# Retention state in two buffers, its snapshots on ScalarE and the xi scaling on POOL, in a hybrid attention and retention layer

## The chip, the cores and the metric

The kernel runs on all 8 cores of one Trainium2 chip, one stream of the batch on each core, with no exchange between them. The metric is the device time in microseconds of the slowest core. Engines are named as in the profile: PE (TensorE), DVE (VectorE), ACT (ScalarE), POOL (GpSimd), SP (SyncE, which here only issues DMAs).

## The reference

One layer of a streaming encoder: RMSNorm, one input projection of 6144 columns, a differential attention branch (A), a retention branch (B), gates, output projections, residual. Each core has 2048 new tokens of a prompt and 64 tokens of a running stream. What the change touches is branch B, for 4 heads with keys and values of 128 and chunks of 64 tokens:

```python
s = jnp.einsum('bnthd,bnshd->bnhts', qc, kc) * d_intra
intra = jnp.einsum('bnhts,bnshe->bnthe', s, vc)
u = jnp.einsum('bnshd,bnshe,hs->nbhde', kc, vc, zeta)
decay_c = jnp.exp(CHUNK * log_g)[None, :, None, None]
def step(r, u_n):
    return decay_c * r + u_n, r
r_final, r_before = lax.scan(step, r0, u)
cross = jnp.einsum('bnthd,nbhde,ht->bnthe', qc, r_before, xi)
o = (intra + cross).reshape(B, T, H_B, DV_B)
```

The state r is 4 heads of 128x128 in fp32. It is updated once per chunk, and the state from before each chunk is needed for the cross term, where q is scaled by xi, which depends on the head and on the place in the chunk. The sample stream starts from a given state, the prompt from zero; both final states are outputs.

## The kernel before

The kernel has a norm and transpose stage, then branch A (attention; tiles t = 0 to 4), then branch B (the retention stage), then stage C (gates and output projections). A barrier stands between stages: the first instruction of every engine in the new stage waits for the last instruction of every engine and for all DMAs issued since the barrier before. Tile t = 0 is the 64 sample tokens, tiles 1 to 4 are 512 prompt tokens each.

Every operation is recorded by `P.op(engine, ...)` with names (keys) of what it reads and writes. Each engine runs its operations in the order in which they were recorded, and waits on semaphores for the writers of what it reads, and for the readers and writers of what it overwrites. A key is a whole name: `qbT` is one key for all four heads, and so is `qbxT`. Line 53 and line 58 of the kernel are the helper's lines for named and for lambda operations, so most instructions show one of these two; line 167 is that of the semaphore waits.

The retention stage begins at line 874. Per tile (line 901 on), in the recorded order:

1. Per block of 128 tokens, two token-major projections of 8 matmuls each (lines 907 to 922): k scaled to `kb_tm` and v to `vb_tm` by ACT, and v times zeta to `zv_tm` by DVE.
2. `stepA_chunk` 0 to 3 (line 942): four small matmuls each, the update product u of a chunk, into PSUM banks 4 to 7. Then one DVE copy of the state `r32` as bf16 into `rst` for chunk 0.
3. For each head h: `fm_head(h)` (line 923), three feature-major projections of 8 matmuls each into four rotating banks: q (ACT copies it to `qbT`, DVE multiplies it by xi into `qbxT`), k (ACT scales it into `kbT`), z (ACT takes a tanh, DVE makes the gate product `szbT` from it). After it, for h of 1 and 2, `stepA_chunk` for chunks 4 to 7, which needs banks whose u has been read. Then `stepB_chunk` for chunks 2h and 2h+1 (line 951), on DVE: multiply the state by the decay, add u from PSUM, copy the state as bf16 into `rst` for the next chunk (not after the last).
4. `stepC1` and `stepC2` for each head (lines 962 and 988): scores, the mask multiply by `Dtab` on DVE, intra and cross products, then a mean of squares, Ln, Exp, and two DVE products into `obT`.

In the tile t = 1, the sample's final state is stored by SP (`r_s`) and `r32` is cleared (lines 904 to 906). In the tile t = 4, behind `fm_head(3)`, POOL issues the four loads of stage C's columns of `w_in` into `W` (`load_w(4096)`, line 1011); each waits until the matmuls that read the same quarter of `W` are done. POOL has nothing else to do in the retention stage but four weight loads at its start. After the tiles the prompt's final state is stored (line 1024), and the barrier ahead of stage C follows (line 1028).

Of the kernel before, what the change touches and what calls it, by code (L numbers as in the profile page):

```python
# [6 lines left out]
F32 = mybir.dt.float32  # L7
BF = mybir.dt.bfloat16
AF = mybir.ActivationFunctionType
ALU = mybir.AluOpType  # L10
# [266 lines left out]
def _build_program(stop_at, nc_holder):  # L277
    nc = bass.Bass("TRN2", target_bir_lowering=False)
    P = Prog(nc)
# [18 lines left out]
    st = din("st", [4, 128, 128])  # L298
# [21 lines left out]
    r_p = dout("r_p", [4, 128, 128])  # L320
    k_s = dout("k_s", [NS, 512])
    v_s = dout("v_s", [NS, 512])
    r_s = dout("r_s", [4, 128, 128])

    def sb(name, shape, dt):
        return nc.alloc_sbuf_tensor(name, list(shape), dt)
# [12 lines left out]
    xi = sb("xi", [128, 4, 64], F32)  # L339
# [8 lines left out]
    lamt = sb("lamt", [128, 4, 64], F32)  # L348
    lams = sb("lams", [128, 4], F32)
    r32 = sb("r32", [128, 4, 128], F32)  # L350
    ssx = sb("ssx", [128, 17], F32)
    rsx = sb("rsx", [128, 17], F32)
    kT_s = sb("kT_s", [128, 4, NS], BF)
# [14 lines left out]
    banks = [psall[:, i * 512:(i + 1) * 512] for i in range(8)]  # L368
# [14 lines left out]
    def pk(b):  # L383
        return "ps%d" % b
# [16 lines left out]
    def dma(eng, out, in_, reads=(), writes=()):  # L401
        P.op(eng, lambda e: e.dma_start(out=out, in_=in_), reads=reads, writes=writes, dma=True)
# [11 lines left out]
    for i in range(4):  # L414
# [9 lines left out]
         reads=["bgh"], writes=["bgh"])  # L424
    P.op("dve", lambda e: e.tensor_scalar(out=qkg[:, 1:2], in0=qkg[:, 1:2], scalar1=8.0, scalar2=None, op0=ALU.mult),
         reads=["qkg"], writes=["qkg"])
    P.op("dve", lambda e: e.tensor_scalar(out=gsub[:], in0=gsub[:], scalar1=(1.0 - LAM_INIT) * 0.5, scalar2=None,
                                          op0=ALU.mult), reads=["gsub"], writes=["gsub"])
    for j in range(1, 8):
        P.op("dve", lambda e, j=j: e.tensor_copy(out=gkbc8[:, j, :], in_=gkbc8[:, 0, :]), reads=["gkbc8"],  # L430
             writes=["gkbc8_%d" % j])
    P.op("dve", lambda e: e.tensor_scalar(out=gkbc8[:].rearrange("p a b -> p (a b)"),
                                          in0=gkbc8[:].rearrange("p a b -> p (a b)"), scalar1=8.0, scalar2=None,
                                          op0=ALU.mult), reads=["gkbc8"] + ["gkbc8_%d" % j for j in range(1, 8)],
         writes=["gkbc8"])
    P.op("dve", lambda e: e.tensor_tensor(out=lamt[:, 0, :], in0=lamt[:, 0, :], in1=lamt[:, 1, :], op=ALU.mult),
         reads=["lamt"], writes=["lamt"])
    P.op("dve", lambda e: e.tensor_tensor(out=lamt[:, 2, :], in0=lamt[:, 2, :], in1=lamt[:, 3, :], op=ALU.mult),
         reads=["lamt"], writes=["lamt"])
    P.op("dve", lambda e: e.tensor_reduce(out=lams[:, 0:1], in_=lamt[:, 0, :], axis=AX.X, op=ALU.add),  # L440
         reads=["lamt"], writes=["lams0"])
    P.op("dve", lambda e: e.tensor_reduce(out=lams[:, 1:2], in_=lamt[:, 2, :], axis=AX.X, op=ALU.add),
         reads=["lamt"], writes=["lams1"])
    P.op("act", lambda e: e.activation(out=lams[:, 2:4], in_=lams[:, 0:2], func=AF.Exp), reads=["lams0", "lams1"],
         writes=["lams2"])
    P.op("dve", lambda e: e.tensor_tensor(out=neglam[:], in0=lams[:, 3:4], in1=lams[:, 2:3], op=ALU.subtract),
         reads=["lams2"], writes=["neglam"])
    P.op("dve", lambda e: e.tensor_scalar(out=neglam[:], in0=neglam[:], scalar1=-LAM_INIT, scalar2=None, op0=ALU.add),
         reads=["neglam"], writes=["neglam"])
# [6 lines left out]
    def load_w(col0):  # L456
        for g in range(4):
# [12 lines left out]
         reads=["gbc"], writes=["gbc"])  # L470
    p0_pending = []
    for b in range(17):
# [3 lines left out]
        src = x_s if b == 0 else x_p[(b - 1) * 128:b * 128, :]  # L476
# [3 lines left out]
             reads=["xin%d" % (b % 4)], writes=["junk", "ssx%d" % b])  # L480
        P.op("act", lambda e, nt=nt, b=b: e.activation(out=rsx[0:nt, b:b + 1], in_=ssx[0:nt, b:b + 1], func=AF.Ln,
                                                      bias=epscol[0:nt, 2:3], scale=1.0),
             reads=["ssx%d" % b, "epscol"], writes=["rsxa%d" % b])
# [3 lines left out]
            out=xb[0:nt, :], in0=xi_[0:nt, :], scalar=rsx[0:nt, b:b + 1], in1=gbc[0:nt, :], op0=ALU.mult,  # L487
# [5 lines left out]
        for kc in range(8):  # L493
            P.op("pe", lambda e, pst=pst, xb=xb, nt=nt, kc=kc: e.transpose(
                out=pst[:, kc * 128:kc * 128 + nt], in_=xb[0:nt, kc * 128:(kc + 1) * 128], identity=ident[0:nt, 0:nt]),
                reads=["xnb%d" % (b % 4), "ident"], writes=[pk(bk)])
# [294 lines left out]
    for t in range(5):  # L791
        tc0, nq, blks = tile_info(t)
# [100 lines left out]
    gto = talloc("gto", 512, F32)  # L893
    KSC = 128.0 ** -0.5

    dma("sp", r32[:], st.rearrange("h d e -> d h e"), writes=["r32"])
    for h in range(4):
        P.op("dve", "memset", writes=["decbc"], ap=decbc[:, h, :], constant=DECAY[h])
    sdc = [0]
# [1 line left out]
    for t in range(5):  # L901
        tc0, nq, blks = tile_info(t)
        nch = nq // 64
        if t == 1:
            dma("sp", r_s.rearrange("h d e -> d h e"), r32[:], reads=["r32"])
            P.op("dve", "memset", writes=["r32"], ap=r32[:].rearrange("p h e -> p (h e)"), constant=0.0)
        for bi, b in enumerate(blks):
            c0, nt = blk_info(b)
            bk_ = gbank()
# [13 lines left out]
        def fm_head(h):  # L923
            bq = gbank()
            mm_fm(bq, tc0, nq, 0 + 128 * h, "W0")
            P.op("act", lambda e, bq=bq, h=h: e.activation(out=qbT[:, h, 0:nq], in_=banks[bq][:, 0:nq], func=AF.Copy),
                 reads=[pk(bq)], writes=["qbT"])
            P.op("dve", lambda e, bq=bq, h=h: e.tensor_tensor(
                out=qbxT[:, h, 0:nq].rearrange("p (n c) -> p n c", c=64),
                in0=banks[bq][:, 0:nq].rearrange("p (n c) -> p n c", c=64),  # L930
                in1=xi[:, h, :].unsqueeze(1).to_broadcast([128, nch, 64]), op=ALU.mult),
                reads=[pk(bq), "xi"], writes=["qbxT"])
            bk_ = gbank()
            mm_fm(bk_, tc0, nq, 512 + 128 * h, "W1")
            P.op("act", lambda e, bk_=bk_, h=h: e.mul(out=kbT[:, h, 0:nq], in_=banks[bk_][:, 0:nq], mul=KSC), reads=[pk(bk_)],
                 writes=["kbT"])
            bz = gbank()
            mm_fm(bz, tc0, nq, 1536 + 128 * h, "W3")
            silu_fm(bz, nq, szbT[:, h, 0:nq], "szbT", h)
# [9 lines left out]
                     rhs=zv_tm[64 * cc:64 * cc + 64, bi, h * 128:(h + 1) * 128], start=True, stop=True)  # L949

        def stepB_chunk(ci):
            r32f = r32[:].rearrange("p h e -> p (h e)")
            ub = 4 + ci % 4
            P.op("dve", "tensor_tensor", reads=["r32", "decbc"], writes=["r32"], out=r32f, in0=r32f,
                 in1=decbc[:].rearrange("p h e -> p (h e)"), op=ALU.mult)
            P.op("dve", "tensor_tensor", reads=["r32", pk(ub)], writes=["r32"], out=r32f, in0=r32f,
                 in1=banks[ub][:, 0:512], op=ALU.add)
            if ci + 1 < nch:
                P.op("dve", "tensor_copy", reads=["r32"], writes=["rst_%d" % (ci + 1)], out=rst[:, :, ci + 1, :],
                     in_=r32[:])  # L960

        def stepC1(h):
            ob = 2 + (h % 2)
# [40 lines left out]

        for ci in range(min(4, nch)):
            stepA_chunk(ci)
        P.op("dve", "tensor_copy", reads=["r32"], writes=["rst_0"], out=rst[:, :, 0, :], in_=r32[:])
        for h in range(4):
            fm_head(h)
            if t == 4 and h == 3:  # L1010
# [9 lines left out]
        for h in range(4):  # L1020
            if h + 1 < 4:
                stepC1(h + 1)
            stepC2(h)
    dma("sp", r_p.rearrange("h d e -> d h e"), r32[:], reads=["r32"])
    OBT_ALL = ["obT%d_%d" % (t, h) for t in range(5) for h in range(4)]

    ckpt("B")
# [124 lines left out]
```

How the kernel before makes its waits and increments, by code:

```python
        def run_engine(ename, eng, final=False):  # L161
            waited = {}
            def wait(n, v):
                if v <= 0 or waited.get(n, 0) >= v:
                    return
                eng.wait_ge(sems[n], v)
                waited[n] = v
            for o in by_eng[ename]:
                need = {}
                for d in o["rdeps"]:
                    n, v = ops[d]["sig"]
                    if need.get(n, 0) < v:
                        need[n] = v
                if o["dma"]:
                    n, v = o["prev_same_sem"]
                    if need.get(n, 0) < v:
                        need[n] = v
                for n, v in need.items():
                    wait(n, v)
                ins = o["fn"](eng)
                if o["sig"] is not None:
                    n, v = o["sig"]
                    ins.then_inc(sems[n], 16 if o["dma"] else 1)
            if final:
                for n in names:
                    if n.startswith("dma"):
                        wait(n, final_counts[n])
```

## Time and profile before

| | |
|---|---|
| median of 2 runs | 1293.04 us (1292.05 to 1294.04) |
| profiled execution | 1294.95 us |
| its span, slowest core (core 2) | 1293.2 us |
| spans of the cores | 1280.9 to 1293.2 us |
| busy: PE, PE weight loads, DVE, ACT, POOL | 920.2, 424.6, 455.7, 511.1, 89.5 us |
| retention stage on core 2 | about 749 to 1041 us of the span |

The profile is of one execution. A row of a timeline has the start in us from the span's start, the us that it lasts, engine, line, operation, output and input, and in brackets the idle time before it with what ended it. Buffers that share one allocation show its name: `TMP` holds most tiles of the retention stage (`qbT`, `qbxT`, `rst` and others), `r` is the state, `psall` is PSUM. DVE's copy of the state to bf16 is called CAST.

### The profile page before, as it was taken

How to read it: one execution, taken by the hardware profiler on the slowest of the kernel's cores; microseconds unless marked ns; L12 is line 12 of the kernel's file. 1: busy time of each engine (PE TensorE's matmuls, PEld its weight loads, DVE VectorE, ACT ScalarE, POOL GpSimd, SP SyncE). 2: the span in 40 equal slices, each digit the busy share in tenths (PEclk: the TensorE clock that was granted, in tenths of full speed). 3: DMA queues.
4: the chain of work that ended last, by engine and by line, in shares of the span. 5: the costliest groups of instructions: out<-in, count | busy, mean ns of one | idle time of the engine just before them, and what ended most of it. 6: DMA issues, size and time to landing. Idle time of an engine off the chain costs nothing.

```text
span 1293.2 us, 16210 instructions; the slowest of 8 cores (1280.9 to 1293.2 us)
## 1 busy us (share of the span) xinstructions
PE 920.2 (71%) x5198; PEld 424.6 (33%) x5272; DVE 455.7 (35%) x719; ACT 511.1 (40%) x863; POOL 89.5 (7%) x90
## 2 busy tenths in 40 slices
PE   0257566774777688777877649394948589999995
PEld 0134344331332232223222224242423344444442
DVE  0561111444534363227032224535353632222232
ACT  0545444443445545654566533333333232112120
POOL 1010110000000000001000010000000112111120
PEclk9995555786787888889889869696978789999998
DMA  9868763100000010003700080000000730302213
GB/s 139 212 129 79 66 66 34 41 25 1 29 37 1 1 65 1 1 1 87 109 1 1 1 137 11 0 1 1 1 1 1 106 67 1 131 33 98 70 61 114
DMA packets 63234, 63.35 MB, mean 49 GB/s; under 512 B 36080, under 2 KB 50160, under 8 KB 63152
## 3 DMA queue, kind: packets, MB, share of 16 engines
q0 software_dynamic: 47776, 25.72, 16.2%
q1 hardware_dynamic: 15376, 36.59, 8.8%
q8 instruction: 45, 0.74, 0.2%
q14 instruction: 37, 0.30, 0.1%
HBM read 70.20 MB, written 17.83 MB: 68 GB/s over the span
## 4 chain that ended last, share of the span: by engine, by line
PE 54%; ACT 13%; DVE 10%; DMA 10%; issue 9%; another core or an unknown queue 1%; SPq 1%; POOL 1%; DVEq 0%; ACTq 0%; POOLq 0%
PE psall L58 32%; PE psall L53 22%; ACT TMP L53 10%; DVE TMP L53 6%; DMA KV<-cv 4%; DMA TMP<-x_p 4%; DVE TMP L58 2%; DMA lamt<-lamv 2%; DVE r L53 2%; ACT TMP L58 2%; ACT L53 1%; SPq L58 1%; ACT L58 1%; ACTq L167 0%
## 5 line engine op out<-in xcount | busy, mean ns | idle before, releaser
L53 PE MATMUL psall<-TMP,KV 128*128 128x64 bf16 (+8 forms) x1143 | 247.6, 320 | 109.9 <-ACT TMP L53 40.9
L53 ACT ACTIVATE TMP<-psall,btab 128x128 bf16<-128x128 f32 (+4 forms) x288 | 200.7, 708 | 160.9 <-PE psall L53 159.0
L58 PE MATMUL psall<-XNT,W 128*128 128x512 bf16 (+1 forms) x1255 | 247.2, 353 | 8.1 <-DVE obT L53 3.5
L53 PE MATMUL psall<-TMP,ones 128*128 128x64 bf16 (+4 forms) x611 | 179.7, 330 | 30.8 <-ACT TMP L53 24.0
L58 PE MATMUL psall<-W,XNT 128*128 128x512 bf16 (+1 forms) x665 | 170.0, 417 | 36.1 <-DVE TMP L53 17.2
L53 PEld LDWEIGHTS psall<-TMP,KV 64*128 64x128 bf16 (+1 forms) x1152 | 86.2, 103 | 271.0 <-issue 240.4
L58 PEld LDWEIGHTS psall<-XNT,W 128*128 128x128 bf16 x1280 | 111.7, 102 | 132.5 <-issue 19.2
L58 DVE SCALAR_TENSOR_TENSOR TMP<-TMP,psall 128x512 f32<-128x512 f32 (+3 forms) x120 | 70.2, 593 | 159.9 <-PE psall L58 87.4
L58 ACT ACTIVATE TMP<-psall,bgh 128x512 f32<-128x512 f32 (+1 forms) x80 | 48.3, 612 | 172.8 <-PE psall L58 170.5
L58 ACT ACTIVATE TMP<-psall 128x512 bf16<-128x512 f32 (+4 forms) x114 | 61.4, 544 | 132.4 <-PE psall L58 117.4
L58 PEld LDWEIGHTS psall<-W,XNT 128*128 128x128 bf16 (+1 forms) x680 | 71.5, 107 | 118.4 <-issue 55.4
L53 DVE TENSOR_TENSOR TMP<-TMP 128x512 f32<-128x512 f32 (+1 forms) x60 | 34.1, 597 | 182.7 <-ACT TMP L53 182.2
L53 PEld LDWEIGHTS psall<-TMP,ones 128*128 128x128 bf16 x624 | 65.4, 111 | 58.3 <-issue 44.8
L53 PE MATMUL psall<-TMP 64*128 64x128 bf16 (+4 forms) x400 | 34.1, 250 | 70.6 <-DVE TMP L53 44.3
L53 ACT ACTIVATE TMP<-TMP 128x8 f32<-128x8 f32 (+7 forms) x121 | 67.1, 555 | 40.0 <-DVE TMP L53 29.0
L53 DVE COPY TMP<-psall 128x1024 f32<-128x1024 f32 (+1 forms) x40 | 39.6, 1032 | 113.3 <-PE psall L53 113.3
L58 PE MATMUL psall<-ident,TMP 128*128 128x128 bf16 (+1 forms) x136 | 16.8, 302 | 67.8 <-DVE TMP L58 67.8
L58 PE MATMUL psall<-KV,TMP 128*128 128x512 bf16 (+1 forms) x266 | 59.9, 379 | 4.0 <-POOL TMP L58 3.7
L58 POOL TENSOR_TENSOR TMP<-TMP 128x512 bf16<-128x512 f32 (+1 forms) x40 | 43.0, 1077 | 210.2 <-DVE TMP L58 178.5
L53 ACT ACTIVATE TMP<-psall 128x512 f32<-128x512 f32 (+3 forms) x71 | 37.5, 566 | 46.8 <-PE psall L53 27.6
L53 DVE TENSOR_TENSOR TMP<-psall,TMP 128x512 f32<-128x512 f32 (+4 forms) x54 | 33.7, 651 | 56.7 <-ACT TMP L53 56.7
L53 ACT ACTIVATE TMP<-psall,epscol 128x512 f32<-128x512 f32 (+1 forms) x40 | 24.5, 612 | 73.7 <-PE psall L53 63.3
(78 smaller groups left out, 673.6 us busy)
## 6 DMA issues: line engine op xcount, KB each, us to landing
TMP<-x_p SPq DMA_DIRECT2D x32, 512.0 KB, 4.6
W<-w_in POOLq DMA_DIRECT2D x12, 1024.0 KB, 20.1
y_p<-TMP SPq DMA_DIRECT2D x16, 512.0 KB, 2.9
KV<-ck POOLq DMA_DIRECT2D x4, 1024.0 KB, 13.1
KV<-cv POOLq DMA_DIRECT2D x4, 1024.0 KB, 12.7
v_p<-TMP SPq DMA_DIRECT2D x16, 256.0 KB, 2.0
k_p<-TMP SPq DMA_DIRECT2D x16, 256.0 KB, 2.0
KV<-w_out POOLq DMA_DIRECT2D x2, 1024.0 KB, 25.4
```

Source lines behind the costliest of these rows:

```text
L53: fn = (lambda e, name=name, kw=kw: getattr(e, name)(**kw))
L58: fn = (lambda e, rname=rname, rargs=rargs, rkw=rkw: getattr(e, rname)(*rargs, **rkw))
```

## The change

The state gets a second buffer. Each `stepB_chunk` reads one and writes the other, and a variable that is flipped while the program is built tells which. Keys are `r32_0` and `r32_1`. The bf16 snapshot into `rst` behind each update (seven per 512-token tile) is made by ACT instead of DVE; the one for chunk 0 stays with DVE. The multiplication of q by xi is made by POOL instead of DVE, from `qbT` (bf16, in SBUF) instead of from the fp32 projection in PSUM. The store of the sample state reads one buffer while the other is cleared.

```diff
+    r32b = sb("r32b", [128, 4, 128], F32)
+    r32p = [r32, r32b]
+    rpar = [0]
...
         if t == 1:
-            dma("sp", r_s.rearrange("h d e -> d h e"), r32[:], reads=["r32"])
-            P.op("dve", "memset", writes=["r32"], ap=r32[:].rearrange("p h e -> p (h e)"), constant=0.0)
+            dma("sp", r_s.rearrange("h d e -> d h e"), r32p[rpar[0]][:], reads=["r32_%d" % rpar[0]])
+            rpar[0] ^= 1
+            P.op("dve", "memset", writes=["r32_%d" % rpar[0]], ap=r32p[rpar[0]][:].rearrange("p h e -> p (h e)"),
+                 constant=0.0)
...
-            P.op("dve", lambda e, bq=bq, h=h: e.tensor_tensor(
-                out=qbxT[:, h, 0:nq].rearrange("p (n c) -> p n c", c=64),
-                in0=banks[bq][:, 0:nq].rearrange("p (n c) -> p n c", c=64),
-                in1=xi[:, h, :].unsqueeze(1).to_broadcast([128, nch, 64]), op=ALU.mult),
-                reads=[pk(bq), "xi"], writes=["qbxT"])
+            P.op("pool", "tensor_tensor", reads=["qbT", "xi"], writes=["qbxT"],
+                 out=qbxT[:, h, 0:nq].rearrange("p (n c) -> p n c", c=64),
+                 in0=qbT[:, h, 0:nq].rearrange("p (n c) -> p n c", c=64),
+                 in1=xi[:, h, :].unsqueeze(1).to_broadcast([128, nch, 64]), op=ALU.mult)
...
         def stepB_chunk(ci):
-            r32f = r32[:].rearrange("p h e -> p (h e)")
+            src, dst = r32p[rpar[0]], r32p[1 - rpar[0]]
+            ks, kd = "r32_%d" % rpar[0], "r32_%d" % (1 - rpar[0])
+            rpar[0] ^= 1
             ub = 4 + ci % 4
-            P.op("dve", "tensor_tensor", reads=["r32", "decbc"], writes=["r32"], out=r32f, in0=r32f,
-                 in1=decbc[:].rearrange("p h e -> p (h e)"), op=ALU.mult)
-            P.op("dve", "tensor_tensor", reads=["r32", pk(ub)], writes=["r32"], out=r32f, in0=r32f,
-                 in1=banks[ub][:, 0:512], op=ALU.add)
+            P.op("dve", "tensor_tensor", reads=[ks, "decbc"], writes=[kd], out=dst[:].rearrange("p h e -> p (h e)"),
+                 in0=src[:].rearrange("p h e -> p (h e)"), in1=decbc[:].rearrange("p h e -> p (h e)"), op=ALU.mult)
+            P.op("dve", "tensor_tensor", reads=[kd, pk(ub)], writes=[kd], out=dst[:].rearrange("p h e -> p (h e)"),
+                 in0=dst[:].rearrange("p h e -> p (h e)"), in1=banks[ub][:, 0:512], op=ALU.add)
             if ci + 1 < nch:
-                P.op("dve", "tensor_copy", reads=["r32"], writes=["rst_%d" % (ci + 1)], out=rst[:, :, ci + 1, :],
-                     in_=r32[:])
+                P.op("act", "activation", reads=[kd], writes=["rst_%d" % (ci + 1)], out=rst[:, :, ci + 1, :],
+                     in_=dst[:], func=AF.Copy)
```

## Rows read from the trace of the kernel before

**Rows 1.** The page: the chain that ended last, its shares by engine.
```profile
PE 54%; ACT 13%; DVE 10%; DMA 10%; issue 9%; another core or an unknown queue 1%; SPq 1%; POOL 1%; DVEq 0%; ACTq 0%; POOLq 0%
```

**Rows 2.** Busy by stretch: us; PE, PEld, DVE, ACT, POOL busy; clock; DMA; GB/s.
```profile
840.00:906.90 66.90, 46.31 (x255) 22.07 (x260) 29.86 (x49) 21.71 (x34) 0.00 (x0) 0.78 0.00 1
...
857.30:880.20 22.90, 21.71 (x109) 9.73 (x110) 15.57 (x27) 7.75 (x13) 0.00 (x0) 1.00 0.00 1
880.20:886.00 5.80, 0.38 (x4) 0.24 (x4) 4.87 (x8) 0.60 (x1) 0.00 (x0) 0.74 0.00 0
```

**Rows 3.** Timeline of PE in tile 2.
```profile
868.89 0.38 PE L53 MATMUL psall<-TMP 64*128 64x128 bf16 x4 [0.91 <-DVE r L53]
...
886.03 1.44 PE L53 MATMUL psall<-TMP 128*128 128x128 bf16 x16 [4.82 <-DVE TMP L53]
```

**Rows 4.** Timeline of DVE, tile 2, and one cast in tile 4.
```profile
880.98 0.69 DVE L58 SCALAR_TENSOR_TENSOR TMP<-TMP,psall 128x512 bf16<-128x512 f32 x1 [0.29 <-ACT TMP L58]
881.58 0.68 DVE L53 TENSOR_TENSOR r<-r,TMP 128x512 f32<-128x512 f32 x1
882.37 0.69 DVE L53 TENSOR_TENSOR r<-r,psall 128x512 f32<-128x512 f32 x1
883.16 0.43 DVE L53 CAST TMP<-r 128x512 bf16<-128x512 f32 x1
883.69 0.69 DVE L53 TENSOR_TENSOR r<-r,TMP 128x512 f32<-128x512 f32 x1
884.49 0.69 DVE L53 TENSOR_TENSOR r<-r,psall 128x512 f32<-128x512 f32 x1
885.09 0.68 DVE L53 TENSOR_TENSOR TMP<-psall,Dtab 128x512 bf16<-128x512 f32 x1
...
1010.90 0.85 DVE L53 CAST TMP<-r 128x512 bf16<-128x512 f32 x1
```

**Rows 5.** Timeline of ACT: end of tile 1, tile 2, tile 4.
```profile
835.55 0.63 ACT L53 ACTIVATE TMP<-TMP 128x512 f32<-128x512 f32 x1
836.08 0.58 ACT L53 ACTIVATE TMP<-psall 128x512 bf16<-128x512 f32 x1
...
863.85 1.08 ACT L58 ACTIVATE TMP<-psall 128x512 f32<-128x512 f32 x2
...
880.28 0.60 ACT L58 ACTIVATE TMP<-psall 128x512 f32<-128x512 f32 x1 [1.13 <-PE psall L58]
...
997.21 1.08 ACT L58 ACTIVATE TMP<-psall 128x512 f32<-128x512 f32 x2
```

**Rows 6.** Timeline of DVE: clearing of the state, xi multiply.
```profile
774.41 0.48 DVE L53 MEMSET r<- 128x512 f32 x1 [0.44 <-DMA r_s<-r]
...
859.81 0.69 DVE L58 TENSOR_TENSOR TMP<-psall,xi 128x512 bf16<-128x512 f32 x1 [1.38 <-ACT TMP L58]
```

**Rows 7.** Groups of POOL by shape: count, busy us, mean ns, idle before.
```profile
L58 POOL TENSOR_TENSOR TMP<-TMP 128x512 bf16<-128x512 f32 x32 | 40.5, 1268 | 176.1 <-DVE TMP L58 176.1
L53 POOL TENSOR_TENSOR TMP<-TMP 128x512 bf16<-128x512 f32 x16 | 16.6, 1038 | 457.4 <-DVE TMP L53 407.5 <-PE psall L53 49.9
...
L58 POOL TENSOR_TENSOR TMP<-TMP 128x64 bf16<-128x64 f32 x8 | 2.5, 317 | 34.1 <-PE psall L58 31.7 <-DVE TMP L58 2.4
```

**Rows 8.** Timeline of POOL in tile 4.
```profile
1010.64 0.89 POOL L58 DMA_DIRECT2D W<-w_in  x1 [258.63 <-PE psall L58]
1012.49 2.74 POOL L58 DMA_DIRECT2D W<-w_in  x3 [0.96 <-PE psall L58]
```

**Rows 9.** Tile W on POOL, 990 to 1060: us from issue to landing.
```profile
DMA to landing us min/median/max: 11.2/19.5/26.1
```

**Rows 10.** Timeline of PE, first matmuls of stage C.
```profile
1041.53 1.01 PE L58 MATMUL psall<-XNT,W 128*128 128x64 bf16 x16 [3.49 <-DVE obT L53]
```

**Rows 11.** Timeline of PE, token-major projections of tiles 2 and 3.
```profile
839.95 16.67 PE L58 MATMUL psall<-W,XNT 128*128 128x512 bf16 x63 [2.56 <-DVE TMP L53]
...
906.93 15.61 PE L58 MATMUL psall<-W,XNT 128*128 128x512 bf16 x63 [2.44 <-DVE TMP L53]
```

More of the change, by code:

```diff
@@ L894, in _build_program @@
     KSC = 128.0 ** -0.5
-    dma("sp", r32[:], st.rearrange("h d e -> d h e"), writes=["r32"])
+    dma("sp", r32[:], st.rearrange("h d e -> d h e"), writes=["r32_0"])
     for h in range(4):
@@ L1006, in _build_program @@
             stepA_chunk(ci)
-        P.op("dve", "tensor_copy", reads=["r32"], writes=["rst_0"], out=rst[:, :, 0, :], in_=r32[:])
+        P.op("dve", "tensor_copy", reads=["r32_%d" % rpar[0]], writes=["rst_0"], out=rst[:, :, 0, :],
+             in_=r32p[rpar[0]][:])
         for h in range(4):
@@ L1023, in _build_program @@
             stepC2(h)
-    dma("sp", r_p.rearrange("h d e -> d h e"), r32[:], reads=["r32"])
+    dma("sp", r_p.rearrange("h d e -> d h e"), r32p[rpar[0]][:], reads=["r32_%d" % rpar[0]])
     OBT_ALL = ["obT%d_%d" % (t, h) for t in range(5) for h in range(4)]
```

## The prediction

> **What bounds the kernel now.** I first read the page's shares by engine: TensorE makes up 54% of the chain that ended last, ScalarE 13% and VectorE 10% [rows 1], so no engine bounds the kernel alone, and each stage must be read by itself. The change touches only the retention stage. It has a small tile of 64 tokens and four tiles of 512 that repeat one pattern. The busy table shows tile 2, 840.0 to 906.9 [rows 2], my model; inside it are three parts with different limits.
>
> First come eight token-major projections, on TensorE alone. Then, from 857.3 to 880.2, the four heads: TensorE is busy 21.7 of 22.9 us and VectorE 15.6 [rows 2]; this is where the changed instructions lie. Then the output part, a serial relay of matmul, mask, ScalarE and VectorE: in its first 5.8 us TensorE is busy 0.4 us while VectorE is busy 4.9, and the granted clock averages 0.74 there [rows 2].
>
> In the heads part two waits of TensorE lie on the chain. One is 0.91 us in front of the second update product of head 1, released by VectorE's state update [rows 3]. The other is 4.82 us in front of the first masked-score product, released by the mask multiply [rows 3]. The second is the one that sets the end: once head 3's tanh ends (880.88), VectorE runs the gate product, then update 6, its snapshot, update 7, and only then the mask of head 0 at 885.09 [rows 4]. So the tile's length hangs on **when the tanh of head 3 ends, plus VectorE's tail behind it**. The tanh of head 3 starts at 880.28 and that of head 0 at 863.85 [rows 5], 16.43 us for three heads, 5.48 each. That is TensorE's own pace: VectorE waits 0.29 us for the tanh, and ScalarE 1.13 us for TensorE [rows 4, 5]. The other three tiles repeat this within 0.1 us.
>
> **The change, part by part.**
>
> *Second state buffer.* It removes waits only where a reader held the buffer. VectorE wrote and read the one buffer itself, in order; the multiply still needs the last add. In the t = 1 step the clearing of the state waited 0.44 us for the store of the sample state [rows 6], while TensorE already ran the 63 projections, so its cover is some 15 us of matmuls: worth 0. With one buffer the next multiply would have to wait for ScalarE's snapshot; with two, it waits for the snapshot before that one, which is done by then: 0.
>
> *Snapshot from VectorE to ScalarE.* Seven per tile, 0.43 us each, with 0.53 us from its start to the next instruction [rows 4]. VectorE's tail loses the one between updates 6 and 7: the mask comes 0.53 us sooner after the tanh. The other VectorE savings shorten the 0.91 us stall, whose gain is covered by the next loss. For ScalarE's queue is in order, and the two snapshots of a head stand behind its tanh and **ahead of the next head's q copy, k scaling and tanh**. The second one waits for the whole VectorE chain of that head. Count from the end T of a tanh, by the starts in [rows 4]: gate product at T+0.10, multiply T+0.70, add T+1.49; the next multiply follows an add at 0.79, so T+2.28 (now 2.81, behind the snapshot), add T+3.07, ended T+3.76. ScalarE's second snapshot starts at T+3.85. A SBUF-sourced ScalarE instruction of this shape takes 0.63 us, its successor starts 0.53 after it [rows 5], so q copy at T+4.38. PSUM-sourced ones follow each other at 0.48 (two in 1.08, one being 0.60 long) [rows 5], so k at T+4.86, tanh at T+5.34, ended at **T+5.94**; with 0.53 for every step and 0.10 for the hand-over it is 6.05. I take 6.0. That is longer than TensorE's 5.48: a loop ScalarE, VectorE, ScalarE takes over as the bound of the heads.
>
> Three turns make 18.0 in place of 16.43, +1.57, less 0.53 of the tail: **+1.0 us per tile** (0.9 to 1.2). TensorE itself does not wait: four banks rotate, k of head 2 starts near 870.6 and needs the bank of head 1's q, read by T+5.0 = 869.4. The mask of head 0 moves from 885.09 to about 886.1. The snapshot between updates 6 and 7 runs while ScalarE has nothing until 887: 0.
>
> *xi scaling from VectorE to POOL.* VectorE loses 0.69 us per head, all of it in front of a gate product that now waits for ScalarE anyway: 0. POOL has two nearest rows, 1.27 us for two different fp32 inputs and 1.04 for one squared [rows 7]; neither has a bf16 or a repeated input. VectorE's own xi multiply with a repeated input costs what a plain one costs, 0.69 beside 0.69 [rows 4, 6], so I take 1.27 and keep 1.04 to 2.5 (twice). POOL starts at T+5.1 and ends at T+6.4. The next q copy must wait for POOL (one key covers all heads), at T+10.4: hidden, as long as POOL takes under 5.2 us. The head-3 product is ready some 3 us before the cross products at 887: hidden too.
>
> VectorE's state multiply has two SBUF inputs, as POOL's instruction has. The trace shows one instance of the two engines in each other's way: a VectorE cast took 0.85 us instead of 0.43 beside POOL's issue of a load [rows 4, 8]. The Trainium skill (SBUF — State Buffer, The single rule) says that VectorE and GpSimd share a port pair by an exclusive lock, and that a VectorE instruction with two SBUF inputs is blocked by a GpSimd one that reads SBUF. By my places the multiply starts at T+6.7, 0.3 us after POOL ends, so by that rule too the sum is unchanged; but the margin is thin.
>
> *The queue that the xi scaling is put into.* In the last tile POOL also issues the four loads of stage C's weights, in program order behind head 3's xi multiply. Today the first is issued at 1010.64, as soon as TensorE has read its slice, the next three from 1012.49 on [rows 8]; the last, two thirds into those 2.74 us at 1014.3, lands 26.1 us later, at 1040.4 [rows 9]. The barrier ahead of stage C waits for all four, and TensorE starts at 1041.53, released by VectorE's last obT product [rows 10] with a hand-over of 0.2 to 0.3 us: the loads have about **0.9 us of slack**. After the change the first load comes behind the tanh of head 2 (997.81 + 12.0 = 1009.8), the q copy (4.38 on, 0.60 long: 1014.8) and POOL's 1.27 plus 0.1: issued at about 1016.2, 5.6 us later. The landing goes to 1046.0 if the transfers set it from the first issue, to 1045.0 if the last issue counts (the four are then back to back, 1.0 us saved). I take 1045.5; TensorE starts at 1045.7 instead of 1041.53, +4.2, in place of that tile's +1.0. If all four landed 2 us sooner after their issue than now it would be +2, and that is this term's lower end.
>
> *Small tile.* One update, no snapshot, four xi multiplies that take POOL 0.32 each at 64 columns [rows 7]: 0, give or take 0.5, since each can hold a q copy by about its own length at most.
>
> **Sum:** 3 x 1.0 + 4.2 = +7.2 us. The profiled execution took 1294.95 us (span 1293.2), which makes 1302.2; it stood 1.9 above the median of 1293.04, so in terms of medians 1300.2. I say **1300**. The clock adds noise: the 63 projections at a tile's start took 16.67 us in tile 2 and 15.61 in tile 3 [rows 11], the same instructions; I read that as the granted clock coming back later in one than in the other. Four such starts can shift by 2 us either way together.
>
> **The rivals.**
>
> *Head loop stays TensorE's (not slower).* If ScalarE reached the next tanh within 5.48 us, each tile would gain the 0.53 of the tail and 0.5 of the stall: three tiles 1.05 each, 3.2 less. In the last the loads gate: issued behind q copy and POOL, 1.5 us later but back to back, they land 0.5 to 1.5 later against 0.9 of slack, so it keeps about nothing: 1290. For it: VectorE is at 15.6 of 22.9 us there. Against: the snapshot waits on an add that [rows 3] puts on the chain, and the order in the queue is fixed. 12%.
>
> *The loads do not gate.* Only 4 x 1.0: 1297. Against: 0.9 us of slack against 5.6. 12%.
>
> *POOL and VectorE collide.* If POOL's instruction takes over 1.6 us in this form, it runs into the state multiply. At 2.1 us the multiply is held 0.5 us for heads 1, 2 and 3: 1.5 more in each of three tiles, and in the last the loads come 1.0 + 0.8 later: 6.3 on top of 7.2, 1306 (1303 to 1310). The lock that the Trainium skill's page states would be its cause; the stretched cast is its only sign here. 12%.
>
> *POOL becomes the bound (slower than before by over 2%).* q copy, POOL and the key's wait close a ring of 0.6 + 0.1 + P + 0.1; it decides above P = 5.2 us. At P = 7.5 it is 8.3 against 6.0: 2.3 for each of three turns and once more for the cross products that wait for head 3's, 9.2 per tile, 37 in all, and the loads 6 later: 1343. Against: 1.27 is the longest row. 2%.
>
> *The moved work does not matter*, everything hidden, 1293: 4%.
>
> **How the numbers follow.** The forecast has 58%, its own range is 1296 to 1304. From 1291 to 1308 lie nearly all of it, the second rival and the last, most of the collision and half of the first: over eight in ten, the rest being there for terms that this leaves out. Over 2% (26 us, about what one can tell from no change) is reached only by the ring, or by a gain for which a tenth of the stage would have to vanish: faster 0.01, same 0.96, slower 0.03.
>
> **What would show it.** In the changed profile: tanh starts of heads 0 and 3 in a tile 18 us apart; ScalarE idle in front of the second snapshot, released by VectorE's add; VectorE idle over 1.5 us in front of each gate product; the mask of head 0 starting 3.7 us after the end of head 3's tanh (4.2 now); POOL's multiply at 1.3 us; the first weight load issued some 5 us later against TensorE's last q; TensorE's first matmul of stage C released by a DMA. It is wrong if the tanhs stay 16.5 apart (loop misread), if the state multiply takes over 0.8 us (lock), or if stage C is still released by VectorE.

## The result, and the profile after

The changed kernel takes 1301.33 us (median of 17 runs) against 1294.15 us for the kernel before on the same chips: ratio 1.0056, 95% interval 1.0036 to 1.0076, so 7.2 us more (4.7 to 9.8). Two later series beside the experiments gave 1.0058 (1.0040 to 1.0075) and 1.0077 (1.0049 to 1.0105). It is slower, clearly beyond the noise and far inside 2%. The medians are over all executions; those in which the cores of a die ran at a lower granted clock are left out of every ratio.

The page after, chain that ended last by engine, which answers to [rows 1]; then the line that shows where TensorE newly waits.

```profile
PE 50%; DMA 13%; ACT 13%; DVE 10%; issue 9%; another core or an unknown queue 1%; POOL 1%; SPq 1%; ACTq 0%; DVEq 0%; POOLq 0%
...
L58 PE MATMUL psall<-XNT,W 128*128 128x512 bf16 (+1 forms) x1255 | 244.1, 350 | 12.8 <-DMA W<-w_in 8.4
```

DMA has gone from 10% to 13% of the chain, and a weight load ends 8.4 us of TensorE's idle time, which no load did on the slowest core before. The two rows belong to different views: the first is a share of the chain, the second is idle time in front of one group of matmuls.

The timeline of ScalarE on the slowest core after (core 4), tile 2, the part that answers to [rows 5]: start, us, engine, line, operation, idle before and what ended it.

```profile
863.95 0.60 ACT L58 ACTIVATE TMP<-psall 128x512 f32<-128x512 f32 x1
866.82 0.63 ACT L53 ACTIVATE TMP<-r32b 128x512 bf16<-128x512 f32 x1 [2.28 <-DVE r32b L53]
868.41 0.63 ACT L53 ACTIVATE TMP<-r 128x512 bf16<-128x512 f32 x1 [0.96 <-DVE r L53]
868.95 1.55 ACT L58 ACTIVATE TMP<-psall 128x512 bf16<-128x512 f32 x3
872.85 0.63 ACT L53 ACTIVATE TMP<-r32b 128x512 bf16<-128x512 f32 x1 [2.35 <-DVE r32b L53]
874.43 0.63 ACT L53 ACTIVATE TMP<-r 128x512 bf16<-128x512 f32 x1 [0.96 <-DVE r L53]
874.97 1.55 ACT L58 ACTIVATE TMP<-psall 128x512 bf16<-128x512 f32 x3
...
880.92 1.55 ACT L58 ACTIVATE TMP<-psall 128x512 bf16<-128x512 f32 x3
```

The first row is head 0's tanh. ScalarE then stands idle for 2.28 and 0.96 us in front of the two snapshots, although head 1's q lies ready, and does q copy, k scaling and tanh back to back (1.55 us for three) only behind them. The pattern repeats every 6.0 us. The last row shown holds the tanh of head 3, which ends at 882.47.

VectorE's timeline of the same tile, which answers to [rows 4]:

```profile
882.58 0.69 DVE L58 SCALAR_TENSOR_TENSOR TMP<-TMP,psall 128x512 bf16<-128x512 f32 x1 [2.29 <-PE psall L53]
883.18 0.69 DVE L53 TENSOR_TENSOR r32b<-r,TMP 128x512 f32<-128x512 f32 x1
883.98 0.69 DVE L53 TENSOR_TENSOR r32b<-r32b,psall 128x512 f32<-128x512 f32 x1
884.76 0.69 DVE L53 TENSOR_TENSOR r<-r32b,TMP 128x512 f32<-128x512 f32 x1
885.56 0.69 DVE L53 TENSOR_TENSOR r<-r,psall 128x512 f32<-128x512 f32 x1
886.16 0.69 DVE L53 TENSOR_TENSOR TMP<-psall,Dtab 128x512 bf16<-128x512 f32 x1
```

VectorE waits 2.29 us for the tanh of the last head (0.29 before), and the mask stands 3.58 us behind the gate product instead of 4.11. The row names PE as the releaser, but what the gate product reads last is the tanh that ended at 882.47; TensorE had ended head 3's projections by 880.15.

TensorE in tile 2 and at the start of stage C (see [rows 3, 10]), then POOL in tile 4 (see [rows 8]), then the landing of its loads (see [rows 9]):

```profile
868.46 0.38 PE L53 MATMUL psall<-TMP 64*128 64x128 bf16 x4 [0.38 <-DVE r L53]
...
887.10 1.46 PE L53 MATMUL psall<-TMP 128*128 128x128 bf16 x16 [4.58 <-DVE TMP L53]
...
1050.64 1.01 PE L58 MATMUL psall<-XNT,W 128*128 128x64 bf16 x16 [8.42 <-DMA W<-w_in]
```

```profile
1018.14 1.16 POOL L53 TENSOR_TENSOR TMP<-TMP,xi 128x512 bf16<-128x512 bf16 x1 [4.74 <-ACT TMP L58]
1019.24 3.58 POOL L58 DMA_DIRECT2D W<-w_in  x4
```

```profile
DMA to landing us min/median/max: 12.9/21.5/28.4
```

VectorE's last product of the retention stage ended at 1045.43, and TensorE began stage C at 1050.64, 5.2 us later, released by the load. A load is the releaser on all eight cores, in this profile and in those of the two later series. The first row is the stall in front of head 1's second update product: 0.38 us where it was 0.91, as the prediction said of VectorE's savings.

Eight cores and several kernels together, means over the cores of one profiled execution of each kernel, in us. The last column alone comes from all executions. "To the stage" ends where POOL issues `w_oa`; "heads" is from the gate product of head 0 to that of head 3, "tail" from there to the mask; "start" is from the start of a tile's last product to the next tile's first zeta multiply; "four tiles" is from tile 1's first zeta multiply to the end of the last product; "wait" is from there to stage C's first matmul.

```
                     to the   heads  tail  start  four   wait   stage C  ratio to before
                     stage                        tiles
before               741.4    16.47  4.11  6.69   261.3  0.3    254.4    1
changed              739.9    17.90  3.59  7.20   266.3  3.7    252.5    1.0056
changed, 2nd series  739.7    17.90  3.59  7.20   266.2  3.7    251.8    1.0058
changed, 3rd series  739.5    17.90  3.59  7.23   266.4  3.6    250.8    1.0077
snapshots only       737.0    17.90  3.58  6.96   265.6  0.4    253.6    1.0004
the same again       740.9    17.90  3.58  6.93   265.6  0.3    254.2    1.0039
loads first          741.1    17.92  3.59  7.15   266.2  0.3    252.2    1.0025
the same again       738.7    17.90  3.58  7.20   266.2  0.3    252.9    1.0020
xi only              736.9    16.99  3.92  6.65   262.6  0.9    254.4    1.0000
one buffer           735.6    20.10  4.31  6.58   276.4  3.5    253.8    1.0096
xi twice             736.5    19.45  4.37  6.94   274.7  5.0    250.6    1.0123
late snapshots       734.9    16.18  3.65  6.47   257.5  1.8    254.9    0.9966
 + loads first       734.5    16.65  3.94  6.52   260.7  0.3    254.1    0.9976
 + xi on VectorE     738.5    15.94  3.64  5.93   254.4  0.6    251.9    0.9942
```

A multiply is "held" where it takes much longer than its usual time, because of the other engine's (see Xi only). Heads and tail differ by less than 0.1 us from core to core where no multiply is held; the wait differs more, from 1.7 to 5.8 us in the changed kernel. The time to the stage is untouched by any edit and still differs by 7 us in the mean and by some 15 from core to core; that is the noise of these comparisons. Differences of 2 to 3 us between two ratios are therefore not resolved, and where the text goes below that it goes by the stages in the traces.

### The profile page after: what moved, and what is told of

Its sections match the earlier page's. It is cut to its first block, busy times and chain, and to the rows that moved or that the text cites. A ratio compares the mean times of both kernels' runs of the same rounds, so it can differ in the third digit from the quotient of the medians.

```text
span 1302.2 us, 16210 instructions; the slowest of 8 cores (1282.5 to 1302.2 us)
## 1 busy us (share of the span) xinstructions
PE 917.8 (70%) x5198; PEld 424.4 (33%) x5272; DVE 433.2 (33%) x671; ACT 525.2 (40%) x891; POOL 109.6 (8%) x110
## 3 DMA queue, kind: packets, MB, share of 16 engines
q0 software_dynamic: 47776, 25.72, 16.3%
## 4 chain that ended last, share of the span: by engine, by line
PE 50%; DMA 13%; ACT 13%; DVE 10%; issue 9%; another core or an unknown queue 1%; POOL 1%; SPq 1%; ACTq 0%; DVEq 0%; POOLq 0%
PE psall L58 30%; PE psall L53 20%; ACT TMP L53 9%; DVE TMP L53 5%; DMA KV<-cv 5%; DMA TMP<-x_p 4%; DVE TMP L58 2%; ACT TMP L58 2%; DMA lamt<-lamv 2%; DMA W<-w_in 2%; DVE r32b L53 1%; DVE r L53 1%; DMA TMP<-x_s 1%; ACT L53 1%
## 5 line engine op out<-in xcount | busy, mean ns | idle before, releaser
L58 PE MATMUL psall<-XNT,W 128*128 128x512 bf16 (+1 forms) x1255 | 244.1, 350 | 12.8 <-DMA W<-w_in 8.4
L58 PE MATMUL psall<-W,XNT 128*128 128x512 bf16 (+1 forms) x665 | 171.4, 420 | 36.2 <-DVE TMP L53 17.2
L58 PEld LDWEIGHTS psall<-XNT,W 128*128 128x128 bf16 x1280 | 110.5, 101 | 135.2 <-issue 20.8
L58 PE MATMUL psall<-ident,TMP 128*128 128x128 bf16 (+1 forms) x136 | 16.8, 302 | 70.0 <-DVE TMP L58 70.0
L58 POOL TENSOR_TENSOR TMP<-TMP 128x512 bf16<-128x512 f32 (+1 forms) x40 | 42.9, 1076 | 211.4 <-DVE TMP L58 178.5
L53 POOL TENSOR_TENSOR TMP<-TMP 128x512 bf16<-128x512 f32 (+1 forms) x20 | 17.8, 888 | 507.0 <-DVE TMP L53 455.6
L53 PEld LDWEIGHTS psall<-TMP 128*128 128x128 bf16 (+2 forms) x400 | 26.1, 116 | 87.4 <-issue 86.8
```

Of the source, the lines that this page charges most:

```text
L53: fn = (lambda e, name=name, kw=kw: getattr(e, name)(**kw))
L58: fn = (lambda e, rname=rname, rargs=rargs, rkw=rkw: getattr(e, rname)(*rargs, **rkw))
```

## The experiments

Three theories stood against each other. A: the order in ScalarE's queue makes the heads' loop 6.0 us long. B: POOL's multiply delays the weight loads past the end of the stage. C, the rival: it is POOL's multiply that costs, by the waits around it or by shutting out VectorE.

**The changed kernel again, for comparison.**

> The changed kernel as it is, so that the others of this group have it on the same chip. Expected 1.005 to 1.006 times the kernel before; in each tile of 512 tokens 17.9 us from the first to the last tanh of the heads part, the mask 3.7 us behind the last one, and TensorE released into stage C by a weight load.

> The changed kernel once more, beside the next three. Ratio 1.0055 to 1.006.

Measured 1.0058 and 1.0077 (1.0049 to 1.0105), as in the table; the second median lies above what was expected, with 1.0055 to 1.006 inside its interval. Heads, tail and the release by a load are as expected.

**Snapshots only.** The xi scaling goes back to VectorE and PSUM.

```diff
-            P.op("pool", "tensor_tensor", reads=["qbT", "xi"], writes=["qbxT"],
+            P.op("dve", lambda e, bq=bq, h=h: e.tensor_tensor(
...
-                 in0=qbT[:, h, 0:nq].rearrange("p (n c) -> p n c", c=64),
+                in0=banks[bq][:, 0:nq].rearrange("p (n c) -> p n c", c=64),
```

> Two buffers and the snapshots on ScalarE, but the xi scaling back on VectorE. Theory (ScalarE's queue order closes the loop, the POOL multiply only delays the loads): tanh 0 to tanh 3 still 17.9 us, so +1.0 us per tile, and the loads are issued as soon as TensorE has read its slice, so stage C is released by VectorE again: +4 us, ratio 1.003. Rival (the POOL multiply and the wait of the next q copy for it make the loop long): tanhs 16.4 us apart, ratio 0.998.

1.0004 (0.9985 to 1.0022), where 1.003 was expected. The heads part is 17.90 us without any POOL work, which refutes C for the loop, and stage C is released by VectorE again, on seven of the eight cores. The ratio did not show the 4.3 us by which the four tiles are longer (265.6 against 261.3), so it was run again beside the next one:

> Two buffers and the snapshots on ScalarE, the xi scaling on VectorE, a second time. Its heads parts were 17.9 us as in the changed kernel and the loads did not gate, so the traces make it +0.9 us per tile, yet it was measured at 1.0004 where the kernel with the loads ahead, which has the same two properties, was at 1.0025. Theory (chance of the start and of the clock's return): the two come together, 1.001 to 1.003. Rival (the xi scaling on POOL costs about 2.5 us beyond the loads): snap_only stays at 1.000 and the other at 1.0025.

1.0039 (1.0017 to 1.0061), above the 1.001 to 1.003 expected. The two of this kernel and the two of the next one, whose loads are ahead of POOL's multiply, lie at 1.0004, 1.0039 and 1.0025, 1.0020, so both average 1.002; two series of one kernel can differ by 0.0035. The ratios cannot exclude an extra cost of POOL of 1 or 2 us. The traces bound it better: the four tiles take 265.6 us here and 266.2 with POOL, and the tile starts make up those 0.6 us.

**Loads first.** In the last tile POOL issues the loads and then makes head 3's multiply.

```diff
-            P.op("pool", "tensor_tensor", reads=["qbT", "xi"], writes=["qbxT"],
+            if not (t == 4 and h == 3):
+                xi_pool(h)
...
                 load_w(4096)
+                xi_pool(h)
```

> The changed kernel, but in the last tile POOL issues the four weight loads ahead of head 3's xi multiply. Theory (the loads gate stage C only because they stand behind the multiply): stage C is released by VectorE's last product, the +1.0 per tile stays: +4 us, ratio 1.003. Rival (the loads are late because the eight cores share the memory, wherever they are issued): still released by a load, ratio 1.005.

> The changed kernel with the four weight loads ahead of head 3's xi multiply, a second time, beside the one above. Theory 1.002 to 1.003.

1.0025 (1.0009 to 1.0041) and 1.0020 (1.0001 to 1.0040). Stage C's first matmul on the slowest core (core 5), and POOL behind head 2:

```profile
1045.52 1.01 PE L58 MATMUL psall<-XNT,W 128*128 128x64 bf16 x16 [3.46 <-DVE obT L53]
```

```profile
1013.61 0.95 POOL L58 DMA_DIRECT2D W<-w_in  x1 [0.33 <-issue]
1015.46 2.62 POOL L58 DMA_DIRECT2D W<-w_in  x3 [0.90 <-PE psall L58]
1018.08 1.19 POOL L53 TENSOR_TENSOR TMP<-TMP,xi 128x512 bf16<-128x512 bf16 x1
```

The loads are back to following TensorE, the wait is 0.25 us on every core and the heads part unchanged. B is shown: with the snapshots where the change puts them, the place behind the multiply costs 3.4 us, and the rival that the shared memory delays the loads wherever they are issued is refuted. But the place does not cost this by itself. Behind the same multiply the wait is only 0.9 us in the next experiment, where ScalarE's q copy is on time: the last load is then issued 1.4 us later than before, counted from the tile's first gate product, and 4.3 us later in the changed kernel. The loads inherit ScalarE's delay through the multiply.

**Xi only.** The snapshots go back to VectorE (`"act", "activation"` becomes `"dve", "tensor_copy"`), the rest is as changed.

> Two buffers and the xi scaling on POOL, but the snapshots back on VectorE. Theory: the loop stays TensorE's, 16.4 us from tanh 0 to tanh 3 and the mask 4.2 us behind; the first weight load comes some 1.9 us later against TensorE's last q, the last one 0.9 later, against 0.9 us of slack, so +0.5 us, ratio 1.000 to 1.001. Rival (the POOL multiply is the cost): most of the +7 us, ratio 1.004 or more.

1.0000 (0.9985 to 1.0016), as expected, with the loads releasing stage C on four of the cores; that the multiply on POOL is the cost, the rival at 1.004 or more, is refuted. The traces hold something that was not expected: the heads part is 16.3 us in tile 1 and 17.2 to 17.3 in the others. VectorE and then POOL on core 3, tile 3:

```profile
920.28 0.69 DVE L58 SCALAR_TENSOR_TENSOR TMP<-TMP,psall 128x512 bf16<-128x512 f32 x1 [6.18 <-ACT TMP L58]
920.89 1.69 DVE L53 TENSOR_TENSOR r32b<-r,TMP 128x512 f32<-128x512 f32 x1
...
923.47 0.43 DVE L53 CAST TMP<-r32b 128x512 bf16<-128x512 f32 x1
923.81 0.69 DVE L53 TENSOR_TENSOR r<-r32b,TMP 128x512 f32<-128x512 f32 x1
```

```profile
920.87 1.16 POOL L53 TENSOR_TENSOR TMP<-TMP,xi 128x512 bf16<-128x512 bf16 x1 [4.13 <-ACT TMP L58]
928.49 1.48 POOL L53 TENSOR_TENSOR TMP<-TMP,xi 128x512 bf16<-128x512 bf16 x1 [6.46 <-ACT TMP L58]
```

POOL began 0.02 us ahead, and the state multiply took 1.69 us instead of 0.69. At 928.49 it is POOL that came second, behind a multiply begun at 928.25, and took 1.48 instead of 1.16. Seven of VectorE's 32 state multiplies on every core were held here, 6.7 us in all; in the changed kernel none of 256 on eight cores was. Most of the holds have slack; the heads are 0.52 us longer than before and the tail 0.19 shorter, 1.3 us in four tiles. The shorter tail is the second buffer's doing: behind a snapshot the next multiply starts 0.34 us after it (923.47, 923.81), where it was 0.53 in the kernel before [rows 4], because it no longer writes what the snapshot reads.

**Late snapshots.** Each head's two snapshots are recorded behind the next head's projections.

```diff
-                P.op("act", "activation", reads=[kd], writes=["rst_%d" % (ci + 1)], out=rst[:, :, ci + 1, :],
-                     in_=dst[:], func=AF.Copy)
+                snaps.append(dict(reads=[kd], writes=["rst_%d" % (ci + 1)], out=rst[:, :, ci + 1, :],
+                                  in_=dst[:], func=AF.Copy))
...
             fm_head(h)
+            while snaps:
+                P.op("act", "activation", **snaps.pop(0))
```

> The changed kernel, but each head's two snapshots stand in ScalarE's queue behind the next head's q copy, k scaling and tanh. Theory (queue order is the cause): the heads part falls back to TensorE's pace, tanh 0 to tanh 3 about 16 us, the wait ahead of the second update product of head 1 about 0.4 instead of 0.9 us, the mask 3.7 us behind the last tanh: 1.05 us less than before per tile; the loads, behind q copy and POOL, take about 1 us of it back: -3 us, ratio 0.9975. Rival (ScalarE is simply too full with seven more instructions per tile): ratio 1.003 or more.

0.9966 (0.9944 to 0.9989). The same instructions on the same engines in another order: 15.9 us of heads in most tiles instead of 17.9. A is shown, and "ScalarE is too full" is refuted. In the third tile a multiply is held and the heads take 16.9; the loads, still behind POOL's multiply, make TensorE wait 1.8 us in the mean.

> Late snapshots, the xi scaling on POOL, and the weight loads ahead of head 3's xi multiply. Theory: -4 us, ratio 0.997, stage C released by VectorE's last product. The candidate to beat both kernels.

0.9976 (0.9956 to 0.9997): no better, though its loads do not gate. It was expected to beat all others. POOL's last multiply, now behind the loads, meets VectorE's tail (core 5, tile 4):

```profile
1002.48 1.91 DVE L53 TENSOR_TENSOR r32b<-r,TMP 128x512 f32<-128x512 f32 x1
```

```profile
1002.64 1.19 POOL L53 TENSOR_TENSOR TMP<-TMP,xi 128x512 bf16<-128x512 bf16 x1
```

That tile's tail is 4.87 us in place of 3.6, and in three tiles head 0's multiply is held as above, 16.9 us of heads. VectorE's multiply had begun 0.16 us ahead of POOL's, by the records, and was held all the same, on every core. Four held multiplies on each core, where the kernel above has one, make the four tiles 3.2 us longer than there; the loads gave 1.6.

> The same late snapshots, and the xi scaling back on VectorE. Theory: same heads part, the loads issued at once: -4 us, ratio 0.997. If moving the xi scaling had a worth of its own it would be slower than the one with POOL.

0.9942 (0.9917 to 0.9968), 1285.93 us against 1294.38: **faster than both kernels**. No multiply is held, heads 15.94 and tail 3.64. The interval overlaps that of 0.9966, so the ratios alone do not tell the two kernels apart. In the profiles the four tiles are 3.1 us shorter than with late snapshots and POOL (1.6 of it in the tile starts) and the wait 1.2 shorter. So neither a ratio nor a trace shows a gain from the xi scaling on POOL. Against the kernel before, heads and tail give 4 x 1.0 = 4.0 us; the tile starts give another 3 x 0.76 = 2.3 that were not expected (the last section says where they come from), and stage C is 2.5 shorter, which lies within its scatter of 250.6 to 254.9 over all kernels.

**One buffer.** `r32p = [r32, r32]` and the key `r32_0` throughout.

> The changed kernel with the second state buffer taken away. Theory: the second multiply of each head waits for ScalarE's first snapshot, 0.73 us more in the loop and in the tail: tanh 0 to tanh 3 20.1 us, the mask 4.4 us behind, +3.9 us per tile and the loads 1.5 us later than in the changed kernel: +18 us, ratio 1.014. Rival (the second buffer changes nothing): ratio 1.0055.

1.0096 (1.0071 to 1.0122); heads 20.10 us and tail 0.72 us longer than in the changed kernel, as computed. VectorE on core 7:

```profile
865.36 0.69 DVE L53 TENSOR_TENSOR r<-r,psall 128x512 f32<-128x512 f32 x1
866.87 0.69 DVE L53 TENSOR_TENSOR r<-r,TMP 128x512 f32<-128x512 f32 x1 [0.83 <-ACT TMP L53]
```

The ratio is lower than the 1.014 expected. The four tiles, the wait and stage C add to +17.6 us, as computed, while the time is 12 us up; in the profiled execution the cores came to the stage 5.8 us sooner in the mean, which would make up the difference. Whether the other executions did the same no trace tells.

**Xi twice.** POOL makes each multiply two times in a row.

> The changed kernel, but POOL makes each xi multiply twice in a row, so that it is busy from about 5.1 to 7.5 us behind the end of a tanh while VectorE's two-input state multiply is due at 6.7. Theory (POOL and VectorE shut each other out where both read two operands from SBUF, the thin margin of the changed kernel being used up): the state multiply takes 1.3 to 1.7 us instead of 0.69, the loop grows by 0.7 to 1.0 us a turn, tanh 0 to tanh 3 about 20 us, ratio about 1.013. Rival (no exclusion, POOL's work is hidden): tanh 0 to tanh 3 stays 17.9 us, only the loads come 1.2 us later, ratio 1.0065.

1.0123 (1.0099 to 1.0148). VectorE and POOL on core 2:

```profile
864.76 0.69 DVE L58 SCALAR_TENSOR_TENSOR TMP<-TMP,psall 128x512 bf16<-128x512 f32 x1 [2.29 <-ACT TMP L58]
865.37 1.48 DVE L53 TENSOR_TENSOR r32b<-r,TMP 128x512 f32<-128x512 f32 x1
866.95 0.69 DVE L53 TENSOR_TENSOR r32b<-r32b,psall 128x512 f32<-128x512 f32 x1
```

```profile
863.83 2.47 POOL L53 TENSOR_TENSOR TMP<-TMP,xi 128x512 bf16<-128x512 bf16 x2 [7.18 <-ACT TMP L58]
```

The first state multiply behind the gate product of heads 1 to 3 is held in every tile on every core, 96 of 256, 0.79 us each. Heads grow by 1.55 us, two holds, the tail by the third. The gate product just ahead, with one input in PSUM, ran beside POOL at its usual 0.69. The rival, no exclusion, is refuted.

## Why the prediction was right

**The loop of the heads.** Said: a turn of 6.0 us in place of 5.48, +1.57 per tile. Measured: 17.90 for three turns, 5.97 each, +1.43. The working held step by step, since every duration came from a row of the same shape and the queue order could be read from the code; the late snapshots turn it off. In the timeline above the tanh of head 0 ends at 864.55, and the second snapshot and the end of the next tanh come 3.86 and 5.95 us behind it; 3.85 and 5.94 were worked out.

**VectorE's tail.** Said 0.53 us less; measured 4.11 to 3.59, 0.52. Loop and tail together +0.9 per tile, 3.6 in all, where 1.0 per tile was taken.

**POOL's multiply** took 1.16 us where 1.27 was taken, and is hidden in the loop as said. The margin to the state multiply, put at 0.3 us, was there, 0.45 us in tile 2 of the changed kernel (POOL, then VectorE):

```profile
869.67 1.16 POOL L53 TENSOR_TENSOR TMP<-TMP,xi 128x512 bf16<-128x512 bf16 x1 [8.49 <-ACT TMP L58]
```

```profile
871.28 0.68 DVE L53 TENSOR_TENSOR r32b<-r,TMP 128x512 f32<-128x512 f32 x1
```

The collision was named as a rival that decides above 1.6 us; xi twice has 2.47 and shows it, with 0.79 us a hold where 0.5 was priced for 2.1. The Trainium skill (SBUF — State Buffer, Who interferes with whom) states the lock, that the order of issue decides who blocks, and that a VectorE instruction with at most one input in SBUF is not touched. The traces agree on the hold, 1.69 and 1.48 against 0.69, and on the one-input gate product. On the order they agree in the main: the one that starts later by the records is held, except where the two starts lie within 0.01 us, and except for the meeting of 1002.48 and 1002.64 shown above, where VectorE began 0.16 us ahead and was held. Why is open; POOL had come straight from issuing loads. What the prediction did not see is that the snapshots in the wrong place are what keeps the two apart: with ScalarE on time, POOL starts right with VectorE's first multiply.

**The weight loads.** Said: first issue 5.6 us later, TensorE +4.2 in place of +1.0, that is 3.2 for the wait. Measured, means over the cores, counted from the tile's first gate product: the first issue 5.4 us later (12.7 to 18.1), the last 4.3 (16.4 to 20.8). The wait is 3.7 us against 0.3, so 3.4, from 1.7 to 5.8 over the cores and 5.2 on the slowest; why the cores differ so is open. The slack of 0.9 us was read on one core; before the change one of the eight (core 5) was already released by a load, 0.57 us behind the last product. On the slowest core the last load took 28.4 us from its issue where 26.1 was used.

**The second buffer.** Said: 0 against the kernel before. For the clearing of the state that holds: it no longer waits for the store (0.44 us before), but VectorE then waits 6.2 us for ScalarE's next result, so the gain is covered. For VectorE's own order it does not: the prediction has nothing to gain there because VectorE "wrote and read the one buffer itself, in order", and with the snapshots still on VectorE (xi only) the multiply behind one comes 0.19 us sooner, which the tail shows in full, an estimated 0.8 us in four tiles. Where the snapshots are on ScalarE the buffer carries them: without it heads and tail cost 2.9 us more per tile.

**The sum.** Said: +7.2 us and 1300, worked out from the kernel before at 1293.04. Measured: 1301.33 against 1294.15, also 7.2. The two terms that were computed, the loop with its tail and the loads, came to 3.6 + 3.4 = 7.0. That the total agrees to a tenth is luck: in the profiles the tile starts added 3 x 0.5 = 1.5 us, inside the 2 us set aside for the clock, and stage C was 1.9 shorter, of which the prediction said nothing; the interval of the measured difference is 4.7 to 9.8. What is borne out is the mechanism: taking away its parts one by one takes away what each was said to cost.

## What to carry to other kernels

Moving work to an idle engine puts it at a place in that engine's queue, and whatever stands behind it there inherits its wait: write down, for each moved instruction, what it waits for and what is behind it, on POOL the DMAs too. An operation nobody needs soon goes behind those that are due. VectorE and POOL, where each reads two operands from SBUF, held each other up here by 0.3 to 1.2 us a meeting: keep such instructions apart in time, or leave the work where it reads from PSUM.

## What the runs showed of the hardware that was not expected

VectorE's multiply of two SBUF operands and POOL's multiply exclude each other: 0.69 us became 1.47 to 1.91, and POOL's 1.16 became 1.41 to 1.72. A held VectorE multiply ended 0.54 to 0.56 us behind the end of POOL's, in all meetings; a held POOL multiply ended 1.02 to 1.03 behind the end of VectorE's. Which one is held turned on as little as 0.02 us between their starts. That makes the late snapshots with POOL sensitive: head 0's first state multiply and POOL's multiply for head 1 start within 0.13 us of each other, and VectorE's was held there in one tile of four with the loads behind and in three with the loads first.

The granted clock comes back at different times behind a tile's start, and that moves the total by some us. The same 64 projections took 16.7 to 16.8 us in the changed kernel and 15.4 to 15.6 in the fastest one; TensorE on core 3, tiles 2 to 4 of each:

```profile
829.18 16.66 PE L58 MATMUL psall<-W,XNT 128*128 128x512 bf16 x64 [2.56 <-DVE TMP L53]
897.15 16.81 PE L58 MATMUL psall<-W,XNT 128*128 128x512 bf16 x64 [2.44 <-DVE TMP L53]
965.62 16.71 PE L58 MATMUL psall<-W,XNT 128*128 128x512 bf16 x64 [2.69 <-DVE TMP L53]
```

```profile
830.06 15.61 PE L58 MATMUL psall<-W,XNT 128*128 128x512 bf16 x64 [2.56 <-DVE TMP L53]
895.00 15.57 PE L58 MATMUL psall<-W,XNT 128*128 128x512 bf16 x64 [2.45 <-DVE TMP L53]
960.13 15.44 PE L58 MATMUL psall<-W,XNT 128*128 128x512 bf16 x64 [2.69 <-DVE TMP L53]
```

In both TensorE had run through the output part at the level of 1.2 GHz and busy for under half of the time, here in 5 us of the output part ahead of tile 3 (length, busy time of PE, PEld, DVE, ACT and POOL, granted clock, DMA share and GB/s), first the changed kernel, then the fastest one:

```profile
890.00:895.00 5.00, 2.02 (x14) 1.04 (x14) 1.63 (x3) 2.00 (x4) 0.00 (x0) 0.50 0.02 3
```

```profile
885.00:890.00 5.00, 2.02 (x17) 1.28 (x17) 1.98 (x3) 1.45 (x4) 0.00 (x0) 0.50 0.00 0
```

The granted clock of the microsecond in which it rises, tile 3, again the changed kernel first:

```profile
902.15:903.15 1.00, 1.00 (x4) 0.39 (x3) 0.00 (x0) 0.00 (x0) 0.00 (x0) 0.61 0.00 0
898.00:899.00 1.00, 1.00 (x6) 0.41 (x5) 0.00 (x0) 0.42 (x1) 0.00 (x0) 0.87 0.00 0
```

The level of 1.2 GHz ends 5.8 us behind the tile's first projection in the changed kernel and 3.3 us behind it in the fastest. Over tiles 1 to 4 of core 3 it is 5.0, 5.5, 5.8 and 5.6 us against 3.3, 3.4, 3.3 and 3.0, the same on the other cores to within 0.9 us in tile 1 and 0.5 in the others. Against the kernel before (3.3, 5.5, 3.3 and 5.0 us) the level of 1.2 GHz lasts 4.1 us less in tiles 2 to 4 of the fastest; the same work at 2.4 GHz takes half the time, which makes an estimated 2.0 us, and the three tile starts of this core are 2.0 us shorter. That is the 3 x 0.76 us of the tile starts. It also bears out how the prediction read [rows 11]. It is not a matter of the kernel alone: in the kernel before, tiles 2, 3 and 4 have the same instructions and 5.5, 3.3 and 5.0 us. Why is open; no experiment was made on it.
